# A norm's sum of squares from sums taken earlier, and branch addition and norm in one pass

## The edit

While the eight units of a branch come, VectorE and ScalarE also sum, per tile, the square of the gained branch tile and the product of the gained branch tile with `XC`. The sum of squares of the residual is kept from one norm to the next in `XS`. After the last unit TensorE sums these partial sums over features, and VectorE forms the next norm's sum in four operations (`total`): old sum plus twice the factor times the cross sum plus the squared factor times the branch's sum. The second pass of squares falls away. Branch addition and norm run in one pass, tile by tile, with both factors known. Filling matmuls (`keep_busy`) are fewer and in other places, and the last branch of the kernel is left as it was.

```diff
+    ADDED = {name: [[region(f"{name}_{x}{j}", at + 2048 * j + (TC if j else T) * n, [P, TC if j else T])
+                     for n, x in enumerate(("aa", "aq", "bb", "bt"))] for j in range(2)]
+             for name, at in (("post_mix", G0), ("post_mlp", KD * TT + 3072))}
...
-                if e:
-                    keep_busy(7, beside)
...
-        def post_sums(tag, us, ctx):
+        def added_sums(tag, us, ctx, following):
+
 
             if ctx:
                 assert us[-SLOTS] % SLOTS == 3
                 pe.wait_ge(DVE.sem, DVE.at("evict", us[-SLOTS]))
+            keep_busy(7, 6)
+            pe.wait_ge(DVE.sem, DVE.at("evict", us[-2]))
             for j, (t0, nt) in enumerate(parts2(ctx)):
-                sum_squares(tag, j, nt, 4 + j, (0 if j else 8, 16 if j == ctx else 0))
+                sum_a, part_a, sum_b, part_b = ADDED[tag[0]][j]
+                third = bank[following[3] % SLOTS]
+                to_a, to_b = (third[:, 0:TC], third[:, TC:2 * TC]) if j else (bank[6][:], bank[7][:])
+                pe.wait_ge(DVE.sem, DVE.at("ss", tag, j, KD - 2))
+                pe.matmul(bank[4 + j][:, 0:nt], ones[:], SS[j], start=True, stop=False)
+                pe.wait_ge(ACT.sem, ACT.at("sq", tag, j, KD - 1))
+                pe.matmul(bank[4 + j][:, 0:nt], ones[:], SQ[j], start=False, stop=True).then_inc(
+                    PE.sem, PE.tick("sumsq", tag, j))
+                pe.wait_ge(DVE.sem, DVE.at("aa", tag, j, KD - 2))
+                pe.wait_ge(DVE.sem, DVE.at("evict", us[-1]))
+                pe.matmul(to_a, ones[:], sum_a[:], start=True, stop=False)
+                pe.wait_ge(ACT.sem, ACT.at("aq", tag, j, KD - 1))
+                pe.matmul(to_a, ones[:], part_a[:], start=False, stop=True).then_inc(PE.sem, PE.tick("sum_a", tag, j))
+                pe.wait_ge(DVE.sem, DVE.at("bt", tag, j))
+                pe.matmul(to_b, ones[:], sum_b[:], start=True, stop=False)
+                pe.matmul(to_b, ones[:], part_b[:], start=False, stop=True).then_inc(PE.sem, PE.tick("sum_b", tag, j))
+            keep_busy(following[2] % SLOTS, 10 if ctx else 18)
...
-            post_sums(("post_mix", l), ids["out2", l], ctx)
-            tag = ("mlp", l)
-            rounds(norm_sum(tag, 0, TC, T, 4, NORM_2[0], 7))
-            keep_busy(7, 9)
-            opening(opening_of(("mlp1", l, 0)), HH, HL, tag, norm_sum(tag, 1, 0, TC, 5, NORM_2[1]) if ctx else None)
+            added_sums(("post_mix", l), ids["out2", l], ctx, opening_of(("mlp1", l, 0)))
+            opening(opening_of(("mlp1", l, 0)), HH, HL, ("mlp", l))
...
+            if post:
+                act.wait_ge(DVE.sem, DVE.at("total", post, j))
+                rstd(buf[2], XS[j][:], D, eps_col, "rstd", tag, j)
+            else:
+                act.wait_ge(PE.sem, PE.at("sumsq", tag, j))
+                rstd(buf[2], bank[b][:, 0:nt], D, eps_col, "rstd", tag, j)
+            if kept is not None:
+                act.copy(kept, bank[b][:, 0:nt]).then_inc(ACT.sem, ACT.tick())
...
-                yield from norm(tag, j, HH, t0, nt, small[:, 8 * j:8 * j + 8], m2(l, j, row), 4 + j, NORM_2[j], splits)
-
-            def sums(j, t0, nt, splits):
-                made = (lambda k: ("post", post, j, k)) if post else None
-                yield from norm_sum(tag, j, t0, nt, NORM_2[j], made, splits)
+                yield from norm(tag, j, HH, t0, nt, small[:, 8 * j:8 * j + 8], m2(l, j, row), 4 + j, NORM_2[j], splits,
+                                post=post, kept=None if post else XS[j][:])
             if post:
                 post_factors(post, ctx)
-                rounds(sums(0, TC, T, us[AHEAD:]))
-            rounds(chain(0, TC, T, {} if post else {-1: us[2], 0: us[3]}))
+            rounds(chain(0, TC, T, {-1: us[2], 0: us[3]}))
             if ctx:
                 if not post:
                     act.wait_ge(ctx_in.sem, ctx_in.at("ctx"))
-                rounds(sums(1, 0, TC, ()))
+                    rounds(norm_sum(tag, 1, 0, TC, NORM_2[1]))
                 rounds(chain(1, 0, TC, {}))
...
+            if tag == ("post_mlp", DEPTH - 1):
+                return
+            for j, (t0, nt) in enumerate(parts2(ctx)):
+                if n == 0:
+                    act.wait_ge(DVE.sem, DVE.at("gains", tag))
+                elif n > 1:
+                    act.wait_ge(DVE.sem, DVE.at("aa", tag, j, n - 1))
+                act.activation(ADDED[tag[0]][j][1 if n else 0][:], OUT[:, n, t0:t0 + nt], ACTF.Square,
+                               scale=small[:, 16 + 8 * j + n:17 + 8 * j + n]).then_inc(ACT.sem, ACT.tick("aq", tag, j, n))
...
-        def norm(tag, j, hi, lo, t0, h0, nt, buf, splits={}, modulation=None):
+        def norm(tag, j, hi, lo, t0, h0, nt, buf, splits={}, modulation=None, stream=None):
+
 
             made = 0
+            if stream:
+                stream(0)
             if -1 in splits:
                 split_lo(splits[-1])
             v.wait_ge(ACT.sem, ACT.at("rstd", tag, j))
...
                 while made < min(k + 2, KD):
                     if modulation:
                         modulation(made)
+                    if stream and made:
+                        stream(made)
...
-                between(k)
-
-        def post_gains(l, g, row, ctx):
+
+        def post_gains(l, tag, g, row, ctx):
+            v.wait_ge(DVE.sem, DVE.n)
             for j in range(2 if ctx else 1):
                 v.tensor_tensor(small[:, 16 + 8 * j:24 + 8 * j], g, m2(l, j, row), ALU.mult).then_inc(
-                    DVE.sem, DVE.tick())
+                    DVE.sem, DVE.tick(*(() if ctx and not j else ("gains", tag))))
+
+        def added(tag, n, ctx):
+
+            for j, (t0, nt) in enumerate(parts2(ctx)):
+                _, _, sum_b, part_b = ADDED[tag[0]][j]
+                v.wait_ge(DVE.sem, DVE.n)
+                v.scalar_tensor_tensor(part_b[:] if n else sum_b[:], OUT[:, n, t0:t0 + nt],
+                                       small[:, 16 + 8 * j + n:17 + 8 * j + n], XC[:, n, t0:t0 + nt], ALU.mult,
+                                       ALU.mult).then_inc(DVE.sem, DVE.tick(*(("bt", tag, j) if n == KD - 1 else ())))
+                if 0 < n < KD - 1:
+                    v.wait_ge(DVE.sem, DVE.n)
+                    v.tensor_tensor(sum_b[:], sum_b[:], part_b[:], ALU.add).then_inc(DVE.sem, DVE.tick())
+            for j in range(2 if ctx else 1):
+                if n < KD - 1:
+                    add_square(tag, j, n)
+            for j in range(2 if ctx else 1):
+                sum_a, part_a, _, _ = ADDED[tag[0]][j]
+                if 0 < n < KD - 1:
+                    v.wait_ge(ACT.sem, ACT.at("aq", tag, j, n))
+                    v.tensor_tensor(sum_a[:], sum_a[:], part_a[:], ALU.add).then_inc(DVE.sem, DVE.tick("aa", tag, j, n))
+
+        def total(post, j, following):
+
+            y, r, third = ADDED[post[0]][j][0], SQ[j], bank[following[3] % SLOTS]
+            yy, xy = (third[:, 0:TC], third[:, TC:2 * TC]) if j else (bank[6][:], bank[7][:])
+            v.wait_ge(ACT.sem, ACT.at("rstd", post, j))
+            v.wait_ge(PE.sem, PE.at("sum_b", post, j))
+            v.tensor_tensor(y[:], r, yy, ALU.mult).then_inc(DVE.sem, DVE.tick())
+            v.wait_ge(DVE.sem, DVE.n)
+            v.scalar_tensor_tensor(y[:], xy, 2.0, y[:], ALU.mult, ALU.add).then_inc(DVE.sem, DVE.tick())
+            v.wait_ge(DVE.sem, DVE.n)
+            v.tensor_tensor(y[:], y[:], r, ALU.mult).then_inc(DVE.sem, DVE.tick())
+            v.wait_ge(DVE.sem, DVE.n)
+            v.tensor_tensor(XS[j][:], XS[j][:], y[:], ALU.add).then_inc(DVE.sem, DVE.tick("total", post, j))
 
         def enter(l, tag, g, row, us, post, ctx):
 
             for j in range(2 if ctx else 1):
                 norm_gain(g, m2(l, j, row + 1), small[:, 8 * j:8 * j + 8])
             if post:
-                def between(k):
-                    if k % 2 and k > 1:
-                        pair(tag, 0, k // 2 - 1, NORM_2[0])
-                post_norm(post, 0, TC, T, range(KD), between)
-                pair(tag, 0, KD // 2 - 1, NORM_2[0])
-                for u in us[AHEAD:]:
-                    split_lo(u)
+                total(post, 0, us)
+                x = norm(tag, 0, HH, HL, TC, TC, T, NORM_2[0], {0: us[2], 1: us[3]}, None,
+                         lambda k: post_norm(post, 0, TC, T, [k]))
+                next(x)
+                next(x)
                 if ctx:
-                    post_norm(post, 1, 0, TC, range(3))
-            rounds(norm(tag, 0, HH, HL, TC, TC, T, NORM_2[0], {} if post else {-1: us[2], 0: us[3]}))
-            if ctx:
-                if post:
-                    post_norm(post, 1, 0, TC, range(3, KD))
-                for e in range(KD // 2):
-                    pair(tag, 1, e, NORM_2[1])
-                rounds(norm(tag, 1, HH, HL, 0, 0, TC, NORM_2[1]))
+                    total(post, 1, us)
+                rounds(x)
+                if ctx:
+                    rounds(norm(tag, 1, HH, HL, 0, 0, TC, NORM_2[1], {}, None,
```

(86 more changed lines are left out.)

## The computation

```python
def rmsnorm(x, g):
    xf = x.astype(jnp.float32)
    y = xf * lax.rsqrt(jnp.mean(xf * xf, axis=-1, keepdims=True) + EPS)
    return (y * g.astype(jnp.float32)).astype(x.dtype)
...
        hx = modulate(rmsnorm(x, g_pre_mix[l]), mx[0], mx[1])
        hc = modulate(rmsnorm(ctx, g_pre_mix[l]), mc[0], mc[1])
        out_x, out_c = token_mixers(hx, hc, w_in[l], w_out[l], b_gate[l], w_qk_conv[l], g_mlstm_norm[l],
                                    w_dw[l], b_dw[l], g_conv_ln[l], b_conv_ln[l], need_ctx)
        x = x + mx[2] * rmsnorm(out_x, g_post_mix[l])
        hx = modulate(rmsnorm(x, g_pre_mlp[l]), mx[3], mx[4])
        x = x + mx[5] * rmsnorm(sq_relu_mlp(hx, w_mlp1[l], w_mlp2[l]), g_post_mlp[l])
        if need_ctx:
            ctx = ctx + mc[2] * rmsnorm(out_c, g_post_mix[l])
            hc = modulate(rmsnorm(ctx, g_pre_mlp[l]), mc[3], mc[4])
            ctx = ctx + mc[5] * rmsnorm(sq_relu_mlp(hc, w_mlp1[l], w_mlp2[l]), g_post_mlp[l])
```

## The kernel as it stood

| | |
|---|---|
| median of 3 runs | 4043.19 us (4031.84 to 4050.91) |
| profiled execution, its span | 4032.89 us, 4031.6 us |
| PE busy | 3784.3 us (94%) |
| DVE busy (VectorE) | 2331.3 us (58%) |
| ACT busy (ScalarE) | 1346.3 us (33%) |
| chain that ended last | PE 84%, DVE 9%, ACT 4%, DMA 2%, issue 1% |
| split of one weight unit's low part, L1616 | 518 times, mean 1204 ns |

### Profiler output for the unedited kernel

The page is one execution under the profiler, slowest core; times in us unless marked ns, Lnnn a source line. Parts: engine busy times, 40 slices in busy tenths (PEclk is TensorE's granted clock), DMA queues, the critical chain, the costliest instruction groups (busy, mean ns, idle before and its releaser), DMA issues.

```text
span 4031.6 us, 46750 instructions
## 1 busy us (share of the span) xinstructions
PE 3784.3 (94%) x19092; PEld 3125.3 (78%) x19092; DVE 2331.3 (58%) x3901; ACT 1346.3 (33%) x2182; POOL 86.2 (2%) x124
## 2 busy tenths in 40 slices
PE   4999988999999999989999999988999999999998
PEld 3888777778878887777788787677888877677886
DVE  5656565487766565664876567546333356665434
ACT  3322443232242224432322432535112234354222
POOL 0000000000000000000000000000000000000000
PEclk8999998899999999999999999999999999999999
DMA  6665220256646652202555222011222212212332
GB/s 228 193 198 167 83 57 1 68 157 198 194 143 199 193 175 87 63 1 63 177 175 165 68 69 79 1 42 42 63 63 63 63 42 74 73 32 69 95 98 84
DMA packets 570837, 414.23 MB, mean 103 GB/s; under 512 B 10848, under 2 KB 535392, under 8 KB 569856
## 3 DMA queue, kind: packets, MB, share of 16 engines
q1 hardware_dynamic: 531680, 269.52, 23.1%
q0 software_dynamic: 32640, 125.84, 9.2%
q10 hardware_dynamic: 6304, 15.89, 1.1%
HBM read 407.95 MB, written 2.10 MB: 102 GB/s over the span
## 4 chain that ended last, share of the span: by engine, by line
PE 84%; DVE 9%; ACT 4%; DMA 2%; issue 1%; DVEq 0%; ACTq 0%
PE bank L469 25%; PE bank L471 24%; PE bank L470 24%; PE bank L919 1%; DVE WL L1616 1%; PE bank L642 1%; PE bank L831 1%; PE bank L633 1%; DVE OUT L2060 1%; PE bank L889 1%; DVE XC L2062 1%; DVE CA L2104 1%; PE bank L502 1%; DVE ada_dump L1634 1%; DVE WT L2249 1%
## 5 line engine op out<-in xcount | busy, mean ns | idle before, releaser
L469 PE MATMUL bank<-H1H,WH 128*128 128x512 f32 x1856 | 740.5, 399 | 59.0 <-DVE WL L1616 28.9
L1616 DVE TENSOR_TENSOR WL<-stage,WH 128x1024 fp32r<-128x1024 f32 (+1 forms) x518 | 623.2, 1204 | 246.0 <-ACT WH L1012 244.8
L471 PE MATMUL bank<-H1H,WL 128*128 128x512 f32 x1856 | 728.8, 393 | 0.0
L470 PE MATMUL bank<-H1L,WH 128*128 128x512 f32 x1856 | 728.6, 393 | 0.0
L1012 ACT CAST WH<-stage 128x1024 fp32r<-128x1024 f32 (+1 forms) x518 | 534.5, 1033 | 556.3 <-DMA stage<-in_w_mlp 250.4
L469 PE MATMUL bank<-HH,WH 128*128 128x512 f32 (+1 forms) x1584 | 563.0, 355 | 33.4 <-DVE HL L1685 16.0
L470 PE MATMUL bank<-HL,WH 128*128 128x512 f32 (+1 forms) x1584 | 559.0, 353 | 0.0
L471 PE MATMUL bank<-HH,WL 128*128 128x512 f32 (+1 forms) x1584 | 558.5, 353 | 0.0
L470 PE MATMUL bank<-GL,WH 128*128 128x512 f32 (+1 forms) x1472 | 545.9, 371 | 0.0
L469 PE MATMUL bank<-GH,WH 128*128 128x512 f32 (+1 forms) x1472 | 545.7, 371 | 0.0
L471 PE MATMUL bank<-GH,WL 128*128 128x512 f32 (+1 forms) x1472 | 545.5, 371 | 0.0
(11 more groups left out here) (374 smaller groups left out, 3766.1 us busy)
## 6 DMA issues: line engine op xcount, KB each, us to landing
ada_w<-in_w_ada POOLq DMA_DIRECT2D x120, 1024.0 KB, 5.5
stage<-in_w_ffn_in SPq DMA_DIRECT2D x176, 512.0 KB, 3.8
stage<-in_w_mlp SPq DMA_DIRECT2D x128, 512.0 KB, 3.8
stage<-in_w_ffn_out SPq DMA_DIRECT2D x64, 512.0 KB, 4.2
stage<-in_w_in SPq DMA_DIRECT2D x46, 512.0 KB, 3.6
stage<-in_w_mix_in SPq DMA_DIRECT2D x40, 512.0 KB, 3.6
stage<-in_w_ffn_out SPq DMA_DIRECT2D x32, 384.0 KB, 3.3
stage<-in_w_mix_out SPq DMA_DIRECT2D x16, 512.0 KB, 4.1
```

What stands on the lines that cost most here:

```text
L469: pe.matmul(out, WH[:, s, k, :], hi[:, k, t0:t0 + nt], start=first and k == ks[0], stop=False)
L470: pe.matmul(out, WH[:, s, k, :], lo[:, k, t0:t0 + nt], start=False, stop=False)
L471: m = pe.matmul(out, WL[:, s, k, :], hi[:, k, t0:t0 + nt], start=False, stop=last and k == ks[-1])
L1616: v.tensor_tensor(WL[:, s, 0:kt], stage[:, s, 0:kt], WH[:, s, 0:kt].bitcast(F32), ALU.subtract).then_inc(DVE.sem, DVE.tick("w_lo", u))
```

## Measured

The kernel now needs 0.55% less time.

The changed kernel took 4024.98 us (median of 13 runs, 4006.06 to 4030.42) against 4042.79 us before (median of 13 runs). The ratio is 0.9945, with a 95% interval of 0.9931 to 0.996. The prediction was 4022 us in a range of 4008 to 4037, faster by 0.52% where the ratio says 0.55%. The medians lie 17.8 us apart, or 0.44%, so on which side of 0.5% the change falls is not settled.

The account below looks back on a forecast made before the run. TensorE waits for VectorE's normed tiles at three boundaries; with context the end of VectorE's list counts. Savings of 7, 7 and 8 us, 22 in all, less 2 us for the clock, gave a forecast of 4022 us, range 4008 to 4037.

Parts of the forecast that it names:

- The three sizes: Savings forecast at the three boundaries: 7 us at each of the first two, 8 us at the third, 22 us together.
- The path to the first tile: After a branch's last matmul: last sum at 6.2 us, new total 9.2, factor 10.6, first tile 14.5; the gap halves.
- The additions move into the pass: Each tile costs VectorE 2.95 us instead of 1.45; opening stage bound by VectorE, last x tile 37.5 us, context 53.
- two weight splits: VectorE work of 1.2 us each, counted in the time to the last x tile, about 37.5 us.
- The clock: 2 us taken off the saving for a lower clock where context tiles trickle at 1.9 us.
- The third boundary was sized too large: Third boundary: first unit frees its slot, the next weight load follows; 43.9 us before, some 36 after, 8 us less.
- some 36 us: Third boundary: forecast time after the change at which the first unit frees its slot, against 43.9 us before.
- The second boundary gave more: Second boundary: VectorE's list to the last context tile falls from 60.2 to 53 us, a saving of 7 us.
- The slower ending: VectorE falls behind during 24 branch units, TensorE waits 1.5 us in each: 36 us lost, about 4057 us; chance 0.04 slower.

## Afterwards

### Why the prediction was right, and where its sizes were off

A boundary is the stretch from a branch's last matmul until the next stage has its normed tiles (x first, then context, the second of the two token streams); there are three, and the third has no context. The main cause of the gain: at the two boundaries with context VectorE's list of work ends earlier because VectorE waits less, not because it works less. From the branch's last matmul to the last context tile it was busy for 46.1 us before and 45.2 after, and idle for 14.1 and 8.2 us; the list ended after 60.25 and then 53.5 us. What went is mainly the two waits for the context's second sum of squares (4.0 and 1.7 us). With that sum put back for context alone, and x left as in the change, the list ended after 58.9 us, and the ways from these two branches' last matmuls to the next one's became 5.9 and 5.0 us longer: the first lost its whole gain (5.7 us), the second over half of its 9.2.

At the third boundary the cause is another one, TensorE's earlier start. VectorE's list ended after 36.1 us there, where it had been 36.7. TensorE began on the first tile after 14.9 us instead of 26.65, and the first unit of the next stage ended after 38.2 instead of 43.9 us. With all x tiles added first and normed after, the first tile came 10 us later and this stretch, measured to the kernel's end, lost its whole gain of 5.9 us.

The three sizes came out close in their sum by luck as well. Forecast were 7, 7 and 8 us; measured, from one branch's last matmul to the next one's and from the third to the end, 5.7, 9.2 and 5.9. The second boundary made good what the others lacked. The forecast's own sum, 22 us less 2 us for the clock, would give 4023 us and not 4022.

- **The path to the first tile.** The prediction put the last sum at 6.2 us, the new total at 9.2, the factor at 10.6 and the first tile at 14.5 us after the branch's last matmul. The trace of the second boundary has 6.5, 9.5, 10.9 and 14.7.
- **The additions move into the pass.** The prediction said that the additions move into the pass, that a tile then costs VectorE 2.95 us, and that the opening stage becomes bound by it, with the last x tile at 37.5 and the last context tile at 53 us. Measured were 2.9 us, 37.8 and 53.5 us. The 37.5 is lucky in one term: the first tile's 14.5 us, seven more tiles at 2.95 and two weight splits at 1.2 make it up already, without the context's total, which took 1.7 us. It came out because the last x tile, with no addition behind it, follows after 1.6 us and not 2.95. With the additions left out altogether, the list at the first boundary ended 8.8 us earlier still, and the kernel took 3999.6 us. With x added in a pass of its own, TensorE's first tile came 10 us later, and the first two boundaries lost 1.4 and 1.5 us: where TensorE starts matters little there.
- **The clock.** The prediction took off 2 us for a lower clock over the trickling context tiles. At the first boundary the list ended 6.8 us earlier and the next stage went on 5.7 us earlier. The 1.1 us between is the clock: in 5 us around the last context tile it was 0.50, where before it stayed at 1.00, and the next unit's first matmuls took 0.21 us each instead of 0.12. Windows before, then after (busy time of PE, PEld, DVE, ACT and POOL, granted clock, DMA share, GB/s):

```profile
2768.40:2773.40 5.00, 4.13 (x26) 3.27 (x24) 3.87 (x10) 4.74 (x10) 0.00 (x0) 1.00 0.01 3
2773.40:2778.40 5.00, 4.68 (x39) 4.57 (x39) 2.83 (x6) 2.67 (x6) 0.00 (x0) 1.00 0.38 105
```

```profile
2757.31:2762.31 5.00, 3.36 (x12) 2.77 (x13) 2.67 (x7) 2.30 (x5) 0.00 (x0) 0.50 0.00 0
```

At the second boundary nothing more was lost between the list's end and the next stage's start. The change also moved and cut the filling matmuls, which keep TensorE at work in its waits; no run varies them alone, so their part in the clock is open.

- **The third boundary was sized too large**, 8 us against 5.9. The step was the end of the first opening unit, put at "some 36 us" and measured at 38.2. The last tile has no addition behind it and comes only 1.6 us after the one before, so TensorE still works off that one for four units, 2.8 us in all, before it takes the last. With all x tiles added first and normed after, TensorE stood still for longer and ran its first 5 us at a clock of 0.56; an estimated 2.3 of the 6.1 us lost there are the clock (ten matmuls of 0.23 us fewer in these 5 us), the rest the later start.
- **The second boundary gave more**, 9.2 us against 7. Its list ended 6.8 us earlier and the next stage started 6.8 us earlier; most of the rest came later, where a transfer of a Fourier table landed in 8.4 instead of 10.0 us, with a 2.9 us wait of TensorE before and none after. The three kernels made from the changed one had 8.3 to 8.6 us for it, and one of them a wait of 1.5 us. Whether the change has a part in that was not tried; the forecast did not have it.
- **The slower ending did not come.** The prediction saw a loss of 36 us if TensorE had to wait for VectorE during the branch's 24 units. With context a unit still takes 8.34 us, and VectorE is idle 1.4 us ahead of each eviction, where it was 4.1. Without context, ahead of the third boundary, no room is left: VectorE was busy for 22.6 of the last 24 us, where it was 12.1, and began the last eviction 0.4 us after its matmul. TensorE waited for VectorE there 2.8 us in all, against 2.6 before. So the extra work cost TensorE next to nothing.

### What to carry to other kernels

Where an engine's list of work sets when the next stage can run, ask of a change how long that list is, with its waits, and not how early its first result comes: with context a first tile 14 us earlier let that list end 6.8 us earlier. Where the list is not the limit the start does count: without context it ended only 0.6 us earlier, and the rest of the kernel still became 5.9 us shorter. A reduction over a whole tensor that must end before its elements can be used puts a round trip through other engines into that list; formed from sums gathered while the producer still runs, it costs work in idle time instead. Then look at what the pass still holds: with the branch additions left out at the three boundaries, the kernel from the first boundary to its end was 21.7 us shorter still.

### What the runs showed of the hardware

The clock took part of a gain where TensorE had had little to do: 1.1 us at the first boundary, where the granted clock was 0.50 around the last context tile. With all x tiles added first and normed after, TensorE stood still for 10 us at the third boundary, at a clock of 0.54, and 5 us of unbroken work ran at 0.56 before it rose to 1.00: mostly the lower of its two levels, 1.2 and 2.4 GHz. The Trainium skill ("TensorE: Matmul & The Clock Gate", section "What's actually happening") describes a gate that halves the array's clock by how busy TensorE has lately been. The trace agrees, with 13 matmuls in 5 us at 0.56 and 23 at 1.00. Work that comes earlier into such a stretch can be worth less than its start time says.
